# The first norm's squares ahead of the bias table's copy, and the latent's turn between whole projection tiles

## What was changed

The first four loads change places: the identity comes ahead of the columns. ScalarE and VectorE no longer wait for the iota load; the ones are set at VectorE's very start, and ScalarE loads its square root table on them at once. The bias table's copy moves from ahead of the first norm to behind its two tiles of squares and roots. In the mixer the index queries (four whole tiles) and the index key come first, then the two narrow products (now in banks 1 and 2), then the query projection; the latent's turn stands behind two tiles of that, the turn back behind the other two, in banks 4 and 5. The order of the stream follows.

```diff
@@ -173,11 +173,11 @@
         out.append(z.reshape(1, P, D))
 
     w = a["ev_w_in"][0]
-    narrow(w[:, 512:640])
+    tiles(w[:, 640:1152])
     ki = w[:, 1152:1216]
     tiles(np.concatenate([ki, ki], 1))
+    narrow(w[:, 512:640])
     narrow(pad(w[:, 1216:1224]))
-    tiles(w[:, 640:1152])
     tiles(w[:, 0:512])
     per_head(a["ev_a_w_uk"][0], True)
     tiles(w[:, 1224:2248])
@@ -597,7 +597,7 @@
     def __init__(self, c, src, dst, gain, add=None, params=()):
 
         self.c, self.src, self.dst, self.gain, self.add, self.params = c, src, dst, gain, add, params
-        self.ready = c.x_halves
+        self.ready, self.behind = c.x_halves, None
         self.sums, c.last_add = c.last_add, None
         if self.sums:
             self.sums.joined = True
@@ -658,6 +658,8 @@
             self.act_root(A, t)
             if self.sums:
                 self.side.act_at(A, 1 + 2 * t, self.next_tile)
+        if self.behind:
+            self.behind(A)
         for j in range(KT):
             high = self.dst[0][:, j, :]
             if self.gained:
@@ -875,18 +877,18 @@
 class Narrow:
 
 
-    def __init__(self, c, src, ready, by="act"):
-        self.c, self.src, self.ready = c, src, ready
+    def __init__(self, c, src, ready, by="act", bank=0):
+        self.c, self.src, self.ready, self.bank = c, src, ready, bank
         self.g = c.tiles(1)
         self.out = c.span("proj_copied" if by == "act" else "proj_added", 1)
-        self.before = c.hand_over({0: self.out.end()})
+        self.before = c.hand_over({bank: self.out.end()})
 
     def pe(self, T):
         c = self.c
         T.wait_ge(*self.ready)
         T.wait_ge(*c.ready(self.g))
-        if self.before[0]:
-            T.wait_ge(*self.before[0])
+        if self.before[self.bank]:
+            T.wait_ge(*self.before[self.bank])
         out, w = self.product(), c.weights(self.g)
         for t in range(NT):
             for k in range(KT):
@@ -895,7 +897,7 @@
         ins.then_inc(c.used, 1)
 
     def product(self):
-        return self.c.ps[0][:, 0:S].rearrange("p (t n) -> p t n", t=NT)
+        return self.c.ps[self.bank][:, 0:S].rearrange("p (t n) -> p t n", t=NT)
 
     def on_act(self, A):
         self.c.round_through(A, self.g + AHEAD)
@@ -1450,6 +1452,10 @@
         T.matmul(c.ps[0][0:28, :], self.tab[0:32, :], self.oh[0:32, :], start=True, stop=True).then_inc(self.made.sem, 1)
 
     def act(self, A):
+        pass
+
+    def act_copy(self, A):
+
         A.wait_ge(*self.made.end())
         A.activation(self.sb[0:28, :], self.c.ps[0][0:28, :], ACT.Copy, scale=-1.0).then_inc(self.copied.sem, 1)
 
@@ -1599,7 +1605,7 @@
 
 
 class EvenMixer:
-    def __init__(self, c, memory):
+    def __init__(self, c, memory, bias):
         self.c, self.memory = c, memory
         top = c.top
         self.o_feat = c.room("o_ab", [P, KT, S])
@@ -1614,6 +1620,9 @@
         c.row_free = self.lam_read.end()
         self.r_norm = RowLoad(c, "ng01")
         self.norm = Norm(c, c.x, c.ht, col(c, "ng00", 0, 8))
+        self.norm.behind = bias.act_copy
+        self.p_qi = Proj(c, 4, c.ht, self.norm.low.at)
+        self.p_ki = Proj(c, 1, c.ht, self.norm.end())
         mid = c.top
 
         self.ckv = c.room("ckv", [P, NT, P])
@@ -1621,18 +1630,15 @@
         self.st8 = c.room("stat", [P, 8])
         self.h = c.room("h", [P, KT, S])
         self.joined = c.span("joined", 1)
-        self.p_ckv = Narrow(c, self.h, self.joined.end())
+        self.p_ckv, self.p_wi = (Narrow(c, self.h, self.joined.end(), bank=b) for b in (1, 2))
+        self.p_qa = Proj(c, 4, c.ht, self.norm.end(), banks=(3, 0, 1, 2))
         self.rms = Rms(c, NT, P, self.st8)
         self.ckv_scaled = c.span("latent_scaled", NT)
-        self.t_ckv = Turn(c, 1, lambda j, t: self.ckv[:, t, :], "dve")
+        self.t_ckv = Turn(c, 1, lambda j, t: self.ckv[:, t, :], "dve", banks=(4,))
         self.ckv_back, self.ckv_made = c.span("turned", 1), c.span("latent_made", 1)
-        self.before_back = c.hand_over({1: self.ckv_made.end()})
+        self.before_back = c.hand_over({5: self.ckv_made.end()})
         self.kiT, self.wi = c.room("kiT", [P, S]), c.room("wi", [P, NT, P])
         self.qiT, self.qaT = c.room("qiT", [P, 4, S]), c.room("qaT", [P, 4, S])
-        self.p_ki = Proj(c, 1, c.ht, self.norm.end())
-        self.p_wi = Narrow(c, self.h, self.joined.end())
-        self.p_qi = Proj(c, 4, c.ht, self.norm.end())
-        self.p_qa = Proj(c, 4, c.ht, self.norm.end())
 
         self.qlT = c.room("qlT", [P, 8, S])
         self.g_uk = c.tiles(1)
@@ -1700,19 +1706,24 @@
     def pe(self, T):
         c = self.c
         self.norm.pe(T)
+        self.p_qi.pe(T)
+        self.p_ki.pe(T)
         self.p_ckv.pe(T)
+        self.p_wi.pe(T)
+        for j in range(2):
+            self.p_qa.pe(T, j)
         self.t_ckv.pe(T, self.ckv_scaled.end())
+        for j in range(2, 4):
+            self.p_qa.pe(T, j)
         T.wait_ge(*self.t_ckv.out.end())
-        T.wait_ge(*self.before_back[1])
+        T.wait_ge(*self.before_back[5])
         for t in range(NT):
-            ins = T.transpose(c.ps[1][:, t * P:(t + 1) * P], self.ckvT[:, t * P:(t + 1) * P], c.ident[:, :])
+            ins = T.transpose(c.ps[5][:, t * P:(t + 1) * P], self.ckvT[:, t * P:(t + 1) * P], c.ident[:, :])
         ins.then_inc(self.ckv_back.sem, 1)
-        self.p_ki.pe(T)
-        self.p_wi.pe(T)
-        self.p_qi.pe(T)
-        self.p_qa.pe(T)
 
         T.wait_ge(*self.p_qa.out.end())
+        for b in range(4):
+            T.wait_ge(*self.before_uk[b])
         T.wait_ge(*c.ready(self.g_uk))
         w = c.weights(self.g_uk)
         for h in range(8):
@@ -1758,18 +1769,20 @@
     def act(self, A):
         c, a = self.c, self.c.a
         self.norm.act(A)
+        for j, ps in self.p_qi.on_act(A):
+            A.activation(self.qiT[:, j, :], ps, ACT.Copy).then_inc(self.p_qi.out.sem, 1)
+        for j, ps in self.p_ki.on_act(A):
+            A.activation(self.kiT[:, :], ps, ACT.Copy).then_inc(self.p_ki.out.sem, 1)
+        c.round_through(A, self.p_qa.g + 1)
         A.activation(self.ckv[:, :, :], self.p_ckv.on_act(A), ACT.Copy).then_inc(self.p_ckv.out.sem, 1)
         A.wait_ge(*self.p_ckv.out.end())
         self.rms.act(A, lambda i: self.ckv[:, i, :], lambda i: c.work[:, 0, i * P:(i + 1) * P])
+        A.activation(self.wi[:, :, :], self.p_wi.on_act(A), ACT.Copy).then_inc(self.p_wi.out.sem, 1)
+        for j, ps in self.p_qa.on_act(A):
+            A.activation(self.qaT[:, j, :], ps, ACT.Copy).then_inc(self.p_qa.out.sem, 1)
         A.wait_ge(*self.ckv_back.end())
-        A.activation(self.ckv[:, :, :], c.ps[1][:, 0:S].rearrange("p (t n) -> p t n", t=NT),
+        A.activation(self.ckv[:, :, :], c.ps[5][:, 0:S].rearrange("p (t n) -> p t n", t=NT),
                      ACT.Copy).then_inc(self.ckv_made.sem, 1)
-        for j, ps in self.p_ki.on_act(A):
-            A.activation(self.kiT[:, :], ps, ACT.Copy).then_inc(self.p_ki.out.sem, 1)
-        A.activation(self.wi[:, :, :], self.p_wi.on_act(A), ACT.Copy).then_inc(self.p_wi.out.sem, 1)
-        for p, dst in ((self.p_qi, self.qiT), (self.p_qa, self.qaT)):
-            for j, ps in p.on_act(A):
-                A.activation(dst[:, j, :], ps, ACT.Copy).then_inc(p.out.sem, 1)
         c.round_through(A, self.g_uk + AHEAD)
         A.wait_ge(*c.done(self.g_uk))
         for b in range(4):
@@ -1807,17 +1820,19 @@
     def dve(self, V):
         c, v = self.c, self.c.v
         self.norm.dve(V)
+        c.split_through(V, self.p_qi.g + 2)
         V.wait_ge(*self.norm.end())
         V.tensor_tensor(self.h[:, :, :], c.ht[0][:, :, :].bitcast(F32), c.ht[1][:, :, :].bitcast(F32),
                         ALU.add).then_inc(self.joined.sem, 1)
+        c.split_through(V, self.p_qa.g + 1)
         self.rms.dve(V)
         V.wait_ge(*v.last())
         for t in range(NT):
             V.tensor_scalar(self.ckv[:, t, :], self.ckv[:, t, :], self.st8[:, t:t + 1], None,
                             ALU.mult).then_inc(self.ckv_scaled.sem, 1)
+        self.p_qa.split_ahead(V)
         for j, ps in self.t_ckv.each(V):
             V.tensor_scalar(self.ckvT[:, :], ps, col(c, "akv"), None, ALU.mult).then_inc(self.t_ckv.out.sem, 1)
-        self.p_qa.split_ahead(V)
         c.split_through(V, self.g_uk + AHEAD)
         for h in range(8):
             V.wait_ge(*self.relu.at(h))
@@ -4238,11 +4253,12 @@
         self.ones_made = c.span("cleared", 1)
         c.x_ready, c.x_halves = self.l_x.end(), [self.l_x.end()] * 4
         top = c.top
-        self.stages = [BiasTable(c)]
+        bias = BiasTable(c)
+        self.stages = [bias]
         memory = Memory(c)
         c.l_gate = c.landing()
         c.gate_bias = c.l_gate.end()
-        even = EvenMixer(c, memory)
+        even = EvenMixer(c, memory, bias)
         c.top = top
         cross = [CrossAttention(c, 0, even.mem_turn)]
         mods = [Modulation(c, 0)]
@@ -4283,8 +4299,8 @@
 def pool_program(c, G, prog, x, cols, const, out):
 
```

(9 more changed lines are left out.)

## What the kernel has to compute

```python
h = rms_norm(x, g[0])
# even_mixer(h, ...)
z = h @ w_in
q_a, c_kv, q_i, k_i, w_i, q_b, k_b, v_b = jnp.split(z, ...)   # widths 512, 128, 512, 64, 8, 512, 512, 512
c_kv = rms_norm(c_kv, a_kv_norm)
# dsa_attention, with an index that picks keys
q_lat = jnp.einsum('bshd,hdl->bshl', q_a, w_uk)
act = jax.nn.relu(jnp.einsum('bqhd,bsd->bqhs', q_i, k_i))
score = jnp.einsum('bqhs,bqh->bqs', act, w_i)
_, sel = lax.top_k(score, topk)
s = jnp.einsum('bqhl,bqkl->bqkh', q_lat, c_kv[sel]) * scale + table[t5_bucket(sel - tpos)]
```

## The kernel as it stood

| what | value |
|---|---|
| median of three runs | 3441.67 us |
| the profiled execution's own time | 3431.65 us |
| its span | 3429.5 us |
| TensorE matmul busy | 3234.0 us, 94% of the span |
| VectorE busy | 2349.0 us, 68% |
| ScalarE busy | 1879.9 us, 55% |
| ScalarE rounding one tile, mean (L475) | 1050 ns |
| VectorE splitting one tile, mean (L481) | 1223 ns |
| granted TensorE clock, 25 to 30 us | 0.66 |
| granted TensorE clock, 35 to 40 us | 0.66 |
| granted TensorE clock, 40 to 45 us and after, to 80 us | 1.00 |
| share of DMA engines busy, 10 to 30 us | 1.01 to 1.03 |

### Profiler output for the unedited kernel

One profiled execution on the slowest core, in us unless ns is written; L12 is line 12 of the kernel. 1 busy time (PEld: TensorE's weight loads), 2 busy tenths in 40 slices (PEclk: granted clock), 3 DMA queues, 4 the chain that ended last, 5 costly groups with the idle time before them and its releaser, 6 DMA issues.

```text
span 3429.5 us, 60901 instructions
## 1 busy us (share of the span) xinstructions
PE 3234.0 (94%) x19488; PEld 2841.2 (83%) x19488; DVE 2349.0 (68%) x4879; ACT 1879.9 (55%) x3468; POOL 323.1 (9%) x390
## 2 busy tenths in 40 slices
PE   7899999999989999999999879999799999879999
PEld 6779987998978898899888768888679888768887
DVE  3666655665889645675888896665646888896665
ACT  4554445434624545555666785555545666775454
POOL 0200020000000000001333200000001333200000
PEclk9999999999999999999999999999899999999999
DMA  5245552555546452545555406565335555306554
GB/s 204 80 148 179 188 176 99 191 186 178 168 136 199 149 184 79 176 137 181 190 188 189 140 0 205 192 194 186 120 111 184 189 188 189 119 18 204 194 192 151
DMA packets 149254, 547.12 MB, mean 160 GB/s; under 512 B 16650, under 2 KB 16698, under 8 KB 148608
## 3 DMA queue, kind: packets, MB, share of 16 engines
q1 hardware_dynamic: 143136, 521.21, 45.8%
q0 software_dynamic: 5984, 24.08, 2.0%
HBM read 542.01 MB, written 3.20 MB: 159 GB/s over the span
## 4 chain that ended last, share of the span: by engine, by line
PE 60%; issue 20%; DVE 11%; POOL 4%; ACT 4%; POOLq 0%; DVEq 0%; DMA 0%; ACTq 0%
PE bank L549 17%; PE bank L551 17%; PE bank L550 17%; POOL parts L3915 4%; DVE ring_low L481 2%; DVE second_hot L4181 2%; PE bank L1261 2%; DVE first_hot L4176 1%; PE bank L2218 1%; PE bank L631 1%; DVE H L4188 1%; PE bank L1409 1%; ACT ring_high L475 1%; DVE acc L2290 1%; PE bank L2419 1%
## 5 line engine op out<-in xcount | busy, mean ns | idle before, releaser
L481 DVE TENSOR_TENSOR ring_low<-ring,ring_high 128x1024 fp32r<-128x1024 f32 x943 | 1144.8, 1223 | 468.5 <-ACT ring_high L475 464.6
L475 ACT ACTIVATE ring_high<-ring 128x1024 fp32r<-128x1024 f32 x943 | 981.2, 1050 | 114.0 <-PE bank L551 92.8
L3950 PE MATMUL bank<-h_feat,ring_high 128*128 128x512 f32 x2048 | 710.2, 394 | 0.0
L549 PE MATMUL bank<-h_feat,ring_high 128*128 128x256 f32 x1984 | 573.7, 289 | 17.3 <-DVE ring_low L481 11.9
L3951 PE MATMUL bank<-h_feat,ring_low 128*128 128x256 f32 x2048 | 567.5, 277 | 0.0
L550 PE MATMUL bank<-h_feat,ring_low 128*128 128x256 f32 x1984 | 566.6, 286 | 0.0
L551 PE MATMUL bank<-h_feat,ring_high 128*128 128x256 f32 x1984 | 566.4, 285 | 0.0
L549 PE MATMUL bank<-ring_low,hid_high 128*128 128x512 f32 x1280 | 500.0, 391 | 6.0 <-DVE hid_low L4212 4.4
L551 PE MATMUL bank<-ring_high,hid_high 128*128 128x512 f32 x1280 | 500.0, 391 | 0.0
L550 PE MATMUL bank<-ring_high,hid_low 128*128 128x512 f32 x1280 | 499.7, 390 | 0.0
L3950 PEld LDWEIGHTS bank<-h_feat,ring_high 128*128 128x128 f32 x2048 | 384.0, 188 | 89.2
(11 more groups left out here) (554 smaller groups left out, 4215.4 us busy)
## 6 DMA issues: line engine op xcount, KB each, us to landing
ring<-stream SPq DMA_DIRECT2D x994, 512.0 KB, 3.3
row<-rows POOLq DMA_DIRECT2D x15, 512.0 KB, 5.2
bias_c<-bias_by_distance POOLq DMA_DIRECT2D x1, 3072.0 KB, 20.2
x_kept<-x_tok POOLq DMA_DIRECT2D x2, 1024.0 KB, 6.0
x_tok<-x_kept POOLq DMA_DIRECT2D x2, 1024.0 KB, 5.8
bias_a<-bias_by_distance POOLq DMA_DIRECT2D x1, 1536.0 KB, 12.0
x_tok<-x POOLq DMA_DIRECT2D x1, 1024.0 KB, 5.5
mem<-mem POOLq DMA_DIRECT2D x1, 1024.0 KB, 9.5
```

What stands on the lines that cost most here:

```text
L475: A.activation(self.high[:, g % HIGH, :], self.ring[:, g % RING, :], ACT.Copy).then_inc(self.rounded, 1)
L481: V.tensor_tensor(self.low[:, g % RING, :], self.ring[:, g % RING, :], self.high[:, g % HIGH, :].bitcast(F32), ALU.subtract).then_inc(self ...
L549: T.matmul(out, lh, rl, start=start, stop=False, **kw)
L3950: T.matmul(out[:, :], wh[:, at], c.ht_both[:, :, n, :], start=n == 0, stop=False, skip_group_check=True)
```

## Timing with the edit

New time over old: 0.997, so close to no change.

The changed kernel takes 3424.2 us (median of 12 runs, 3418.89 to 3435.2) against 3436.68 us for the kernel before in the same comparison: ratio 0.997, 95% interval 0.9957 to 0.9982. By the medians that is 12.5 us less, by the interval between 6 and 15 us. The ratio is an estimate of its own from all runs, and not the quotient of the two medians. The profiled executions differ by 9.4 us (spans 3429.5 and 3420.1).

What follows compares the result with a forecast made beforehand. The prediction took TensorE to wait for others at the first mixer's start, then to be bound by its own matmuls. The keys' product starts near 57.8 instead of 69.1 us, so 3441.7 - 11.3 = 3430.4 us, range 3424 to 3437.

Steps and rivals of the forecast that it cites:

- feature copies: Start of the first mixer, behind the norm's turns from about 12.3 us: eight copies run from 15.9 to 19.0 us.
- The projections: First mixer: whole tiles begin near 21.3 us, while h is joined; the keys' product starts near 57.8 instead of 69.1.
- small losses: First mixer's projections: latent's turns add about 0.9 us; VectorE splitting a later tile ahead of the latent's copy loses about 0.6.
- The single start at the low clock: First mixer's projections: TensorE pays one slow-clock start, about 1.6 us, where before it was paid twice.
- No late transfers: From the first mixer's start to the keys' product: no transfer seems due in that time.
- the rival: First mixer's start: late query tiles idle TensorE at the low clock, giving about 3450 us; slower was given 0.03.
- so the 11.3 us should stay: Behind the first mixer's keys' product: everything later hangs on it, so its 11.3 us gain reaches the kernel's end.

## Review

### Why the prediction was right, and where it was not

**The cause.** The gain is TensorE's waits taken out of the start of the first mixer. From the first of the norm's turn matmuls to the product of the queries with the latent keys' weights (the keys' product), which everything later hangs on, TensorE has the same 316 matmuls; that product started at 69.08 us before and 57.61 after. The whole kernel took 12.5 us less by the medians, and the two profiled executions are 9.4 us apart. Of the 11.47 us, 3.74 are the earlier start of the norm's turns, 5.67 less idle time and 2.06 less busy time for the same matmuls, as fewer of them ran at the low clock. By parts, in us, each against the kernel before: the front alone (loads, waits, root table and the place of the bias copy), the mixer's order alone, the whole change with the latent's turn and turn back together again behind the latent's product, and the whole change:

| kernel | earlier start | idle time removed | busy time removed | keys' product earlier | median |
|---|---|---|---|---|---|
| before | | | | | 3452.8 |
| front alone | 3.91 | 0.76 | -2.94 | 1.73 | 3449.18 |
| mixer's order alone | 0.20 | 6.19 | 0.09 | 6.48 | 3440.24 |
| changed, latent's turn put back together | 3.84 | 2.30 | -0.76 | 5.38 | 3442.52 |
| changed | 3.74 | 5.67 | 2.06 | 11.47 | 3437.57 |

The medians are of one session, the last line's columns of the first profile. Each line adds up to the keys' product, idle time being the stretch less TensorE's busy time. The two parts alone sum to 8.2 us and together they give 11.5; the first two columns don't explain that (11.1 alone, 9.4 together), the third does (-2.85 alone, +2.06 together). How much of this third column is the parts' doing isn't shown. The norm's turns are the same 32 matmuls everywhere; in five profiles with the new front they start between 12.21 and 12.38 us and take 6.35, 5.58, 5.58, 5.38 and 5.69 us, and with the old front 5.19 and 5.26 in the two profiles of the kernel before but 6.48 with the mixer's order alone. The turn's place between whole tiles has the largest effect of a part taken out of the whole change: put back, it costs 6 us, where the old front costs 5.

**The front.** Forecast: squares near 8.1 us, turns at 12.3, feature copies from 15.9. Measured 8.12, 12.38 and 16.55. The copies were 0.65 us late: the turns start at the slow pace of 0.21 us from one to the next and kept it for some 4 us, where the kernel before kept it for about 3; the forecast had taken over the old 3.67 us from the first turn to the first copy. It also counted the early start as a gain in full; with the front alone only 1.7 of 3.9 us were left at the keys' product.

**The projections.** Forecast: first tile near 21.3, then 36.6 us of work and small losses, the keys' product near 57.8 (the terms add up to 57.9). Measured 21.82, 35.8 and 57.61. The single start at the low clock, sized at 1.6 us from two narrow products of 5.41 and 3.81 us, cost 1.5: ScalarE's copies of the first two tiles began 4.49 and 7.56 us after the first matmul, and 3.15 and 6.03 us after it with the clock kept at 1.00. That idle time ahead of the tiles brings the low clock on was shown by filling it: with the gap full of unused products the clock stayed at 1.00 and the first tile took 2.9 us. The keys' product came no earlier for it (57.53), as the filler held up the first tile by 1.43 us. The Trainium skill, "TensorE: Matmul & The Clock Gate", section "What's actually happening", says that a throttled clock is the default and that activity releases it; the trace agrees, with 0.51 of the full clock from 23.1 to 26.6 us behind a gap of 3.75. The two narrow products took 7.30 together instead of 7.62. For the latent's turn back, which VectorE was to delay by 0.6 us with the split of a later tile, TensorE waited 0.20.

**No late transfers.** The forecast took it that the tiles would be there, though the DMA engines were full to 30 us. They were: TensorE's only long wait from the first tile on was the 3.76 us for its splits, and the rival, late query tiles that idle TensorE at the low clock and bring the time to about 3450 us, had nothing to stand on.

**The step that failed: "so the 11.3 us should stay".** At 129.7 us of the changed kernel the gain was still 11.5 us, but it did not stay whole. In the mixer's second attention, whose instructions are the same, the clock stayed at half speed for about 7 us in the kernel before and for about 17 in the changed one, which had it again for about 3 us from 166.5 us on, and 11.5 us became 6.3. Some 3.1 us came back between 806 and 1205 us, where of two dips of the clock in the kernel before the changed one has the first shorter (0.83 over 20 us, instead of 0.74) and lacks the second. The profiles end 9.4 us apart. Both patterns came back in a second profile of each kernel, in another session, to 0.2 us, so they aren't noise; the stage took 63.9 us before, 69.1 after, 66.6 with the front alone, 70.5 with the mixer's order alone and 72.9 with the latent's turn put back. The last three kernels were 2 to 6 us behind the kernel before at its 806.68 us, though their medians are lower. What fixes the length of a low stretch is open: what differs at the stage's start is when it comes and what ran more than 70 us earlier.

**The sum.** 3430.4 us was forecast, as 3441.7 less 11.3; 3424.2 was measured, beside 3436.7 for the kernel before. The measured time is 6.2 us below the forecast and only 0.2 above the lower end of the range. Of these 6.2 us, 5.0 are the level of the comparison, as the median of three runs that the forecast started from lay that much above the median of twelve, and 1.2 are gain: 12.5 us where 11.3 was forecast. In a later session, in which the kernel before took 3452.8 us, the gain was 15.2. By the medians the executions so gained more than the profiled pair, 9.4 us. The mean granted clock of an execution goes with its time (in that session the kernel before took 3445.5 us at 0.981 and 3459.0 at 0.975), but three digits don't split a difference of 3 to 6 us. That the gain came so near to the forecast is in part luck, the balance of clock effects that nobody had put in. By the interval, 6 to 15 us, no finer statement can be made.

### What to carry to other kernels

Count TensorE's waits in a stage and put whole, independent tiles where they are: behind a norm while a later input is joined, and between a small product and its turn while scale factors are made. A wait costs its length and, where the clock falls behind it, it can cost nearly as much again: for the place of the latent's turn 3.4 us of idle time and 2.8 of slower matmuls. So two cures of one stage need not add: here 1.7 and 6.5 us alone, 11.5 together. Read how far a gain travels by landmarks further on, before it is booked for the end.

### What the runs showed of the hardware that was not expected

- The low stretches of the clock repeat for one kernel and not between kernels. Two profiles of one kernel from different sessions agree within 0.2 us on how long each stage of the first 1200 us takes, low stretches included. The second attention, whose instructions are the same in all kernels, took between 63.9 and 72.9 us. Of the norm's 32 turn matmuls, the same in all, 13 were followed at the slow pace in both profiles of the kernel before, 18 and 17 in those of the changed kernel, and 15, 17, 24 and 25 in the other four kernels.
- Behind that the sessions differ more than the change: the two profiles of the kernel before are 3429.5 and 3444.0 us long, those of the changed one 3420.1 and 3434.1. Why, no run here shows.
- The clock in the record and the pace of the matmuls can disagree at the very start: windows from 12.5 to 16 us of the changed kernel show a granted clock of 1.00, while the turns follow each other at 0.21 us; from 16.5 us on, seven fit in half a microsecond instead of four, 0.11 us apart. The Trainium skill, "TensorE: Matmul & The Clock Gate", section "Wait — 56ns, not 53.3ns?", gives 106.7 ns from start to start for 128 columns at the low clock and 55.6 ns at the full one. The trace agrees with the ratio of the two, and its own paces for these fp32 products are twice as long, 0.21 and 0.11 us; why, no run here shows.
- The clock can fall after the work has begun again: in the changed kernel TensorE's gap ended at 21.82 us, ten matmuls started at the fast pace, and the fall came at 23.1.
